# A recurrent layer by head halves: 64x64 diagonal tiles, chunk sums kept in PSUM, group norm per chunk

## The edit

It works on single 64x64 tiles in place of 128x128 tiles whose off-diagonal halves are zero. The two heads of a pair lie in the two halves of the 128 partitions, and each matmul takes 64 rows and 64 columns of the array, the two halves in turn. Per level U and a transpose of Y (YT, in place of the correction dX) are made and then dY; the masks take half the elements. The products of value and gate, the token rows and the bias rows are put behind the levels. In the loop, Z, dS and O gather all their terms in PSUM, also the old state, by a product with the identity, and ScalarE copies Z. Group norm, transposes and the last products are made per chunk inside and behind the loop, and the first half of w_out is put between them. The LRU's root argument takes exp(-2x) and one VectorE instruction instead of two reciprocals. The bias rows use four groups of 32 rows.

```diff
+JOIN_FILLERS = [[("CB", 0, "v"), ("CB", 1, "v"), ("by_token", 4, "a")],
+                [("CB", 2, "v"), ("CB", 3, "v"), ("by_token", 5, "a")],
+                [("by_token", u, "a") for u in range(4)],
+                [("bias", h, "a") for h in range(NE)],
+                []]
...
+            def head_pairs(b, count, n, lhs, rhs, first=0, start=True, stop=True, own_start=False):
+                for i in range(count):
+                    for r in HEAD_HALVES:
+                        at = (first + i) * n
+                        last = mm(b[r, at:at + n], lhs(r, i), rhs(r, i), start=start and (own_start or i == 0),
+                                  stop=stop and (own_start or i == count - 1), skip_group_check=True)
+                return last
...
+            def gated_products(c):
+                b = fill(pe, ("CB", c))
+                head_pairs(b, 4, P, lambda r, p: KT[r, p, chunk(c)], lambda r, p: QR[r, p, :, chunk(c)],
+                           own_start=True).then_inc(filled, 1)
...
+            def joined(s):
+                for g in range(2):
+                    if s == 1:
+                        pe.wait_ge(inverse_in, g + 1)
+                        wait_taken(pe, ("A", g))
+                    else:
+                        wait_taken(pe, ("dY", s, g))
+                    b = fill(pe, ("U", 2 * s, g))
+                    head_pairs(b, 8, HALF, lambda r, i: AL[r, 8 * g + i, :], lambda r, i: YI[r, 8 * g + i, :],
+                               own_start=True).then_inc(filled, 1)
+                    b = fill(pe, ("YT", s, g))
+                    head_pairs(b, 8, HALF, lambda r, i: YI[r, 8 * g + i, :], lambda r, i: IDH[r, :],
+                               own_start=True).then_inc(filled, 1)
+            def corrections(s):
+                for g in range(2):
+                    wait_taken(pe, ("U", s, g))
+                    wait_taken(pe, ("YT", s // 2, g))
+                    b = fill(pe, ("dY", s, g))
+                    head_pairs(b, 8, HALF, lambda r, i: XI[r, 8 * g + i, :], lambda r, i: UU[r, 8 * g + i, :],
+                               own_start=True).then_inc(filled, 1)
+            def bias_rows(h):
+                b = fill(pe, ("bias", h))
+                r = slice(32 * (h % 4), 32 * (h % 4) + 32)
+                mm(b[:, 0:BIAS_ROW], s_relb[r, h:h + 1].broadcast_to([32, P]), BUCK[r, :],
+                   start=True, stop=True).then_inc(filled, 1)
...
+                corrections(s)
+                if s < LEVELS[-1]:
+                    joined(s)
+                for kind, u, _ in JOIN_FILLERS[n]:
+                    if kind == "CB":
+                        gated_products(u)
+                    elif kind == "by_token":
+                        if u == 4:
+                            pe.wait_ge(shifted, 4)
+                        rows_by_token(u)
+                    else:
+                        bias_rows(u)
+            open_groups = {}
...
+            def values_first(name, c, w):
+                open_groups[name, c] = b = fill(pe, (name, c))
+                return head_pairs(b, 4, HALF, lambda r, p: CB2[r, 4 * c + p, w * HALF:(w + 1) * HALF],
+                                  lambda r, p: TMV[r, c, p, :], stop=False)
+            def state_part(name, c, w):
+                b = open_groups[name, c]
+                return head_pairs(b, 4, HALF, lambda r, p: QR[r, p, w, chunk(c)],
+                                  lambda r, p: ST[c % 2][r, p, :], start=False, stop=name == "Z")
+            def state_first(c):
+                open_groups["dS", c] = b = fill(pe, ("dS", c))
+                head_pairs(b, 4, HALF, lambda r, p: TMT[r, c, p, :], lambda r, p: TMV[r, c, p, :], stop=False)
+            def o_to_channels(c):
+                pe.wait_ge(gn_ready, c + 1)
+                b = fill(pe, ("OT", c))
+                head_pairs(b, 4, HALF, lambda r, p: OO[r, 4 * c + p, :], lambda r, p: IDH[r, :],
+                           own_start=True).then_inc(filled, 1)
...
+                    state_part("Z", c, 0).then_inc(filled, 1)
+                    state_part("O", c, 1)
+                    if c < 3:
+                        head_pairs(open_groups["dS", c], 4, HALF, lambda r, p: IDH[r, :],
+                                   lambda r, p: ST[c % 2][r, p, :], start=False, stop=False)
                 else:
+                    state_first(0)
+                    values_first("O", 0, 1)
+                wait_taken(pe, ("Z", c))
+                b = fill(pe, ("SA", c))
+                head_pairs(b, 4, HALF, lambda r, p: YI[r, 4 * c + p, :], lambda r, p: ZS[r, p, :],
+                           own_start=True).then_inc(filled, 1)
+                if c < 3:
+                    values_first("Z", c + 1, 0)
                 wait_taken(pe, ("SA", c))
                 if c < 3:
+                    head_pairs(open_groups["dS", c], 4, HALF, lambda r, p: TMK[r, c, p, :],
+                               lambda r, p: SAN[r, p, :], start=False).then_inc(filled, 1)
+                head_pairs(open_groups["O", c], 4, HALF, lambda r, p: B1T[r, 4 * c + p, :],
+                           lambda r, p: SAN[r, p, :], start=False).then_inc(filled, 1)
+                if c < 3:
+                    if c < 2:
+                        state_first(c + 1)
+                    values_first("O", c + 1, 1)
+                if c >= 2:
+                    o_to_channels(c - 2)
+            pe.wait_ge(y_low, 1)
+            w_out_unit(0, 0)
+            o_to_channels(2)
+            w_out_unit(0, 1)
+            o_to_channels(3)
+            pe.wait_ge(y_low, 3)
+            w_out_unit(1, 0)
+            pe.wait_ge(y_low, 5)
+            w_out_unit(1, 1)
...
+            def lru_root_arg():
+                v.wait_ge(decay_ready, 1)
+                V(stt(T2, E2, 1.0, T2, ADD, MUL), root_arg)
...
-            lru_decay()
-            for c in range(4):
-                r = slice(64 * (c % 2), 64 * (c % 2) + 64)
-                if c:
-                    b = take(v, ("Z", c))
-                    wait_taken(v, ("ZV", c // 2))
-                    V(tt_(ZS[r, :], b[r, :], ZVAL[r, c // 2, :], ADD), ev)
-                V(ts(SAN[r, :], take(v, ("SA", c))[r, :], -1.0, None, MUL), ev)
-                if c < 3:
-                    b = take(v, ("dS", c)).rearrange("p (h t) -> p h t", h=4)
-                    V(tt_(DS, b, bc(cst("same_head"), 1, [P, 4, P]), MUL), ev)
-                    if c:
-                        V(tt_(DS, DS, ST[c % 2], ADD))
-                    V(tt_(ST[(c + 1) % 2], DS, bc(s_pl[:, :, c], 2, [P, 4, P]), MUL), state_ready)
...
+            for n, s in enumerate(LEVELS):
+                for g in range(2):
+                    q = slice(8 * g, 8 * g + 8)
+                    b = take(v, ("U", s, g)).rearrange("p (h t) -> p h t", h=8)
+                    V(tt_(UU[:, q, :], b, bc(cst(f"join{s}"), 1, shape_g), MUL), ev)
+                between[n]()
+                for g in range(2):
+                    q = slice(8 * g, 8 * g + 8)
+                    b = take(v, ("dY", s, g)).rearrange("p (h t) -> p h t", h=8)
+                    if s < LEVELS[-1]:
+                        V(tt_(YI[:, q, :], YI[:, q, :], b, SUB), ev)
+                    else:
+                        V(tt_(YI[:, q, :], b, YI[:, q, :], SUB), ev)
+                behind(n)
+            shifts_gated()
+            for c in range(4):
+                b = take(v, ("SA", c))[:, 0:T].rearrange("p (h t) -> p h t", h=4)
+                V(d.tensor_copy(SAN, b), ev)
+                if c:
+                    group_variance(c - 1)
+                if c < 3:
+                    b = take(v, ("dS", c))[:, 0:T].rearrange("p (h t) -> p h t", h=4)
+                    V(tt_(ST[(c + 1) % 2], b, bc(s_pl[:, :, c], 2, shape_c), MUL), ev)
+                    v.sem_inc(state_ready, 1)
+                if c:
+                    group_scaled(c - 1)
+                if c == 0:
+                    y_lows(0, slice(0, T))
+                elif c == 2:
+                    lambda_difference()
+                    low()
+                elif c == 3:
+                    low()
+                    y_chunk(0)
+                    y_lows(4, chunk(0))
+                    y_chunk(1)
+                    y_lows(4, chunk(1))
+                group_mean(c)
+            group_variance(3)
+            y_chunk(2)
+            y_lows(4, chunk(2))
+            group_scaled(3)
+            y_chunk(3)
+            y_lows(4, chunk(3))
```

More of the change, by code:

```diff
@@ L71, in const_tables @@
     same = (j // HALF) == (t // HALF)
+    row, col = j % HALF, np.arange(HALF)[None, :]
     parts = {
@@ L74, in const_tables @@
         "same_head": same,
-        "before_same": same & (j < t),
-        "until_same": same & (j <= t),
-        "after_same": same & (j > t),
         "before": (j < t),
         "ones": np.ones((P, P)),
+        "ident_half": (row == col),
+        "before_half": (row < col),
+        "until_half": (row <= col),
     }
     for s in (1, 2, 4, 8, 16, 32):
```

(243 more changed lines are left out.)

140 lines of the change are left out of this document (23 added, 117 removed).

## What the kernel has to compute

```python
def rwkv7_scan(r, w, k, v, kk, a):
    def step(S, inp):
        r_t, w_t, k_t, v_t, kk_t, a_t = inp
        sa = einsum('bhvk,bhk->bhv', S, -kk_t)
        S = S * w_t + sa[..., None] * (kk_t * a_t) + v_t[..., None] * k_t
        return S, einsum('bhvk,bhk->bhv', S, r_t)
...
    o = rwkv7_scan(rh, hs(decay), kh, vh, kk, hs(a))
    on = (o - mean) * rsqrt(var + GN_EPS) * gn_w + gn_b      # per head
    return (on + bonus) * g
...
    a = exp(log_a)
    u = sqrt(-expm1(2 * log_a)) * sigmoid(gate_x) * xf
    h = associative_scan(...)                                # h[t] = a[t] h[t-1] + u[t]
...
    y = concatenate([gelu(lru_g) * h, y_rwkv]) @ w_out
```

## Baseline

| | before |
|---|---|
| median of three runs | 2058.63 us |
| span of the profiled execution | 2053.0 us |
| TensorE (PE) busy | 1911.3 us, 93% |
| VectorE (DVE) busy | 1560.9 us, 76% |
| ScalarE (ACT) busy | 1163.7 us, 57% |
| DMA, mean over the span | 238 GB/s |

### Its profile

How to read it: one execution, slowest core, us unless ns; L and a number is a source line. 1 busy time by engine, 2 the same in 40 slices (tenths; PEclk the granted TensorE clock), 3 DMA queues, 4 the chain that set the end, 5 groups by cost and what they waited for, 6 DMA issues and landing times.

```text
span 2053.0 us, 25736 instructions
## 1 busy us (share of the span) xinstructions
PE 1911.3 (93%) x9348; PEld 1608.3 (78%) x9348; DVE 1560.9 (76%) x1530; ACT 1163.7 (57%) x1218; POOL 59.8 (3%) x85
## 2 busy tenths in 40 slices
PE   7989879999977899999999999999999989888987
PEld 7988767887855788888888888888888877777766
DVE  6873566888675788888888889988888876656754
ACT  6632034434454667766766766767766855545542
POOL 1000001110110000000000000000000000000000
PEclk9997589999977899999999999999999999969978
DMA  6300138997421699999999999999999954213420
GB/s 219 123 1 31 35 109 288 328 327 245 144 92 42 233 373 349 363 372 340 372 348 362 346 360 378 334 373 347 363 371 338 372 209 149 83 42 126 142 79 21
DMA packets 161948, 489.03 MB, mean 238 GB/s; under 512 B 8178, under 2 KB 13427, under 8 KB 161744
## 3 DMA queue, kind: packets, MB, share of 16 engines
q1 hardware_dynamic: 153536, 458.21, 61.7%
q0 software_dynamic: 8336, 29.81, 4.1%
HBM read 485.36 MB, written 2.62 MB: 238 GB/s over the span
## 4 chain that ended last, share of the span: by engine, by line
PE 73%; DVE 10%; issue 10%; ACT 4%; DMA 2%; POOL 0%; DVEq 0%; ACTq 0%; POOLq 0%
PE bank L1139 20%; PE bank L1140 20%; PE bank L1141 20%; DVE weights_at L1888 2%; PE bank L1374 2%; PE bank L1622 2%; PE bank L1348 1%; PE bank L1687 1%; ACT weights_at L2798 1%; PE bank L1336 1%; PE bank L1362 1%; DMA BIG<-in_e_ffn_gate 1%; PE bank L1425 1%; DMA BIG<-in_e_ffn_down 1%; DVE x_low L1915 1%
## 5 line engine op out<-in xcount | busy, mean ns | idle before, releaser
L2456 DVE TENSOR_TENSOR expert_weights_low<-BIG,expert_weights_high 128x2048 fp32r<-128x2048 f32 x336 | 750.2, 2287 | 55.1 <-ACT expert_weights_high L3076 55.0
L3076 ACT ACTIVATE expert_weights_high<-BIG 128x2048 fp32r<-128x2048 f32 x336 | 625.3, 1922 | 63.1 <-DMA BIG<-in_o_moe_up 36.7
L1139 PE MATMUL bank<-expert_weights_high,expert_x_high 128*128 128x512 f32 x896 | 351.5, 392 | 2.9 <-DVE expert_x_low L2521 2.8
L1141 PE MATMUL bank<-expert_weights_low,expert_x_high 128*128 128x512 f32 x896 | 349.0, 389 | 0.0
L1140 PE MATMUL bank<-expert_weights_high,expert_x_low 128*128 128x512 f32 x896 | 348.8, 389 | 0.0
L1888 DVE TENSOR_TENSOR weights_at<-BIG,weights_at 128x2048 fp32r<-128x2048 f32 (+2 forms) x100 | 219.1, 2191 | 85.4 <-ACT weights_at L2798 83.0
L2798 ACT ACTIVATE weights_at<-BIG 128x2048 fp32r<-128x2048 f32 (+2 forms) x100 | 183.6, 1836 | 165.9 <-DMA BIG<-in_e_ffn_down 38.0
L1139 PE MATMUL bank<-weights_at,x_high 128*128 128x512 f32 (+2 forms) x608 | 244.5, 402 | 24.0 <-DVE weights_at L1888 10.3
L1140 PE MATMUL bank<-weights_at,x_low 128*128 128x512 f32 (+2 forms) x608 | 239.1, 393 | 0.0
L1141 PE MATMUL bank<-weights_at,x_high 128*128 128x512 f32 (+2 forms) x608 | 238.8, 393 | 0.0
L1139 PEld LDWEIGHTS bank<-expert_weights_high,expert_x_high 128*128 128x128 f32 x896 | 168.3, 188 | 37.3 <-DVE expert_x_low L2521 3.0
(11 more groups left out here) (398 smaller groups left out, 2407.0 us busy)
## 6 DMA issues: line engine op xcount, KB each, us to landing
BIG<-in_o_moe_gate SPq DMA_DIRECT2D x112, 1024.0 KB, 5.1
BIG<-in_o_moe_up SPq DMA_DIRECT2D x112, 1024.0 KB, 5.2
BIG<-in_o_moe_down SPq DMA_DIRECT2D x112, 1024.0 KB, 5.1
BIG<-in_w_ada POOLq DMA_DIRECT2D x48, 512.0 KB, 5.0
BIG<-in_w_in SPq DMA_DIRECT2D x20, 1024.0 KB, 5.0
BIG<-in_o_w_qkv SPq DMA_DIRECT2D x12, 1024.0 KB, 5.1
BIG<-in_e_w_in SPq DMA_DIRECT2D x10, 1024.0 KB, 5.2
BIG<-in_e_ffn_gate SPq DMA_DIRECT2D x10, 1024.0 KB, 5.4
```

The costliest lines, as they stand in the source:

```text
L1139: mm(b, high_l, high_r, start=start, stop=False, skip_group_check=not check)
L1141: last = mm(b, high_l, low_r, start=False, stop=stop, skip_group_check=not check)
L2456: tt_(E_WL[q % E_SLOTS], half(q % E_SLOTS), E_WH[q % E_SLOTS].bitcast(F32), SUB).then_inc(w_low, 1)
L3076: f(E_WH[q % E_SLOTS], half(q % E_SLOTS), ACT.Copy).then_inc(w_high, 1)
```

## Expected

VectorE's masks, then TensorE's levels and a half-clock chunk loop bound the recurrence; terms -18, +4, -16, -8 gave -38 us at 60 ns, -77 at 35 ns. Likeliest -50: 2009 us, range 1975 to 2045.

## Measured

Run time went down by 4.0%.

The kernel takes 1976.1 us (median of four runs, 1971.36 to 1978.87) against 2058.22 us: the ratio is 0.9595, with a 95% interval of 0.9577 to 0.9613, so some 82 us less. The median lies at the lower end of the predicted 1975 to 2045 us, and the ratio, applied to the 2058.22 us of before, gives 1974.9 us, a hair under it; the forecast of 2009 us was right in direction and too small in size.

The account below looks back on a forecast made before the run.

Parts of the forecast that it names:

- how far the halves overlap: Small tiles throughout the recurrence: two row halves overlap in part, taken as 60 ns an instruction, mean over both clocks.
- a group of four score instructions: Ground for partial overlap: four score instructions took 0.49 and 0.80 us, less than four at full pitch behind one another.
- a sum for halves fully side by side: Whole recurrence: at a 35 ns pitch, if the halves run fully side by side, the saving is 77 us.
- The headline of 50 us: Whole kernel: the likeliest case, put at 50 us saved, giving 2009 us.
- its two sums: Whole recurrence: 38 us saved at 60 ns an instruction, or 77 us saved at a 35 ns pitch.
- First products and masks: First stretch of the recurrence, bound by VectorE's masks: falls from 28.6 to about 11 us (-18).
- Levels: Levels with all fillers, some 1,260 instructions: about 76 us against 72.4 for levels, bias and value products (+4).
- Loop and norm: Chunk loop 44 us against 60 (-16), with 8.6 us of matmuls and some 3 of waits a chunk; norm -8.
- the hidden norm: Group norm done per chunk hides all but a few of its 11 us (-8).
- The other side: Clock stays 0.50, halves in turn at 110 ns: levels grow 65 us, loop 16, time 2115 us; slower 0.13.
- the FFN's fetches: After the recurrence: the FFN's fetches follow the splits and move along.

## Looking back

### Why the prediction was right in direction and too small

**The main cause.** The levels and most of the chunk loop were TensorE's instructions one after the other, and the small tiles made them far cheaper than was forecast. The kernel got 82 us faster (ratio 0.9595, 0.9577 to 0.9613) because a 64x64 tile with 64 columns takes 29 to 31 ns an instruction at full clock when neighbours lie in different halves of the array, where a 128-wide instruction took 114 ns at full clock in the levels (51.35 us for 450) and 232 ns at half clock in the loop. In the levels that outweighs a count that rose from 532 to 1,327 recorded instructions. With the same tiles sent one half after the other the kernel took 2007.45 us: the alternation is worth 31 us, the lower clock of that run included, and running side by side somewhat more, as some pairs were left there. The other 51 or so are the narrow tiles in themselves with all else that changed.

**The step that failed: how far the halves overlap.** The prediction priced a tile alone at some 60 ns at full and 110 ns at half clock, and that was right: 58 and 107 ns were measured. It then let the two halves overlap only "in part" and took 60 ns as the mean. Measured were 29 ns at full and 55 ns at half clock: the instructions come in pairs that start 3 to 7 ns apart, so the overlap is whole. Its ground was misread. It read the duration of a group of four score instructions, 0.49 us at full clock, as four steps; but that duration holds the last one's own 0.27 us, and the single starts in the trace of the kernel before are pairs 6 to 7 ns apart (1782.259 and 1782.265, 1782.472 and 1782.479 us). Cut at 1782.47 us, the same view shows the first pair:

```profile
1782.26 0.38 PE L1751 MATMUL bank<-BIG 64*128 64x128 f32 x2
```

The Trainium skill, page TensorEngine Tiling (Array Packing), section Key Properties, has different tiles run weight loads and matmuls in parallel. The trace agrees, with 58 ns for one tile's instruction and the same 58 ns for a pair.

**The sums.** The forecast also gave a sum for halves fully side by side, with 35 ns: 77 us saved. Its own terms give 82 at that price, and the four chunks that it put at 44 us make 46.6 at 60 ns. That 82 was measured too is partly luck: in that sum the levels would save 28 us and loop with norm 36, and they saved 17.2 and 49.0. The headline of 50 us stood between its two sums and leaned to the wrong one.

**First products and masks: right.** From 28.6 to about 11 us was forecast, 18 us less. It became 28.9 to 8.1 us, 20.8 less. VectorE had 44 instructions there and now has 10: the masks take half the elements, those of the products of value and gate moved under the levels (2.8 us there), and 20 steps (13.9 us) on the matrix to be inverted are gone, as ScalarE now copies it.

**Levels: sign wrong.** They were to grow by 4 us, to 76, and shrank by 17.2, from 72.4 to 55.2 us. In the main stretch 1,056 instructions were busy for 36.81 us, 35 ns each in place of 60, which is 26 us and more than the whole miss of 20.8. Part of it was lost again in the first join: it took 14.3 us with TensorE busy for 11.2, since the chain waited for the LRU gates, and that wait was in no term of the forecast.

**Loop and norm: sign right, half the size.** 24 us were forecast and 49.0 came. A chunk was to take 11 us, 3 of them waits, and the first two took 4.5 us each with 0.5 of waits. On the chain of waits through loop and norm, TensorE's pieces fell from some 41 to 10 us and VectorE's from 28 to 12, so about two thirds of the gain is TensorE's. In the old loop TensorE was busy 52.2 us with 225 instructions at a clock of 0.50; in the new one 12.7 us with 408, 31 ns each, at a clock of 0.96. At half clock, with 55 ns, these would be an estimated 10 us more at most, so the clock is a fair part of it, but not most. Where the old kernel got only its bias rows in four row groups (12 us less), the clock stayed up for the value products and fell at the start of the old loop all the same; where the changed kernel got its bias rows back in one group (6 us slower), the clock fell there and was back before the new loop. In the new loop it stayed at 1.00 while TensorE worked and fell only when TensorE stood waiting for VectorE near the end.

**The parts that hardly counted.** Leaving out the reciprocals alone, in the kernel before, gave a ratio of 1.0013 (0.9995 to 1.003). Putting the LRU's last 6.5 us back into the new loop, or the group norm behind it, gave 1976.96 and 1975.51 us: no difference that the times show. The forecast gave the hidden norm 8 us; not more than some 3 us of that shows in the trace.

**The other side.** Slower was to come from a clock at 0.50 and halves in turn, at 110 ns an instruction and 2115 us. With the halves really in turn the kernel still was 51 us faster than before. The price was near, 107 ns for a tile alone; what did not come was a clock that stays at 0.50: it was 0.81 in the levels and 1.00 in the loop. That the FFN's fetches would move along was right: 81.6 us earlier. How the loop's 49 us divide among narrow tiles, clock, sums in PSUM and moved VectorE work was not tried one by one and stays open.

### What to carry to other kernels

Where 128x128 fp32 tiles hold two independent 64x64 blocks, cut them, and send neighbours to different halves of the array: the order alone decided 31 us here. Before pricing work that the chain of waits shows on VectorE, look at what TensorE would do in its place; the reciprocal with 3.36 us on the chain was worth nothing. Half of a large tile's price was right for a small tile alone (58 against 112 ns at full clock). Whether two tiles run as a pair is read from the starts of single instructions, not from a short group's duration, which holds the last one's own time.

### What the runs showed of the hardware

- Two 64x64 tiles in different row and column halves, writing other partitions of the same PSUM bank, ran side by side: pairs start 3 to 7 ns apart at full clock, 29 ns an instruction, where a tile alone takes 58 ns. The Trainium skill, page TensorEngine Tiling (Array Packing), section Gotcha 1: PSUM Pressure, says that different row tiles can't access the same PSUM bank at the same time. Here, with the halves of the partitions apart, they overlapped.
- With the other order the clock was lower, in the one profiled execution of each: the same 1056 instructions of the levels were granted 0.96 with the halves alternating and 0.81 with the halves in turn, with TensorE busy 36.8 of 38.8 and 61.4 of 63.2 us. From 143 to 148 us of the run with halves in turn TensorE was busy throughout at 0.50: a busy engine at the same work can still lose its clock.
- Bias rows on 32 rows brought the clock down within their stretch in both kernels while TensorE was busy throughout (7.10 of 7.10 us before). In four row groups they took 1.76 us in place of 7.09, and the clock was still at 1.00 behind them.
